# Layer 1's first value groups behind layer 0's last output halves, and the fourth gate group last

## The diff under test

Of the first pair's groups ten instead of sixteen are placed in the last chunk of layer 0. The next six, value groups 1 to 6, go into the first slots behind its last output half, around the two last transposes. In the list of groups the fourth gate group (`('g', 3)`) moves from the eighteenth to the last place, for every pair; scores wait for all groups but that one. For the first pair it is projected after three scores, ahead of the first sums, and evicted after two products.

```diff
 GROUPS = ([('k', n) for n in range(3)] + [('g', n) for n in range(3)] + [('q', n) for n in range(3)] + [('v', m) for m in range(7)]
-          + [('v', 7), ('g', 3), ('q', 3), ('k', 3), ('k', 4), ('v', 8)])
+          + [('v', 7), ('q', 3), ('k', 3), ('k', 4), ('v', 8), ('g', 3)])
 NG = len(GROUPS)
 NEARLY = 16
+WITH_OUTPUTS = 10
@@ main_items
     elif it == NCH - 1:
-        for k in range(NEARLY):
+        for k in range(WITH_OUTPUTS):
             slots[5 + k].append(('P', k))
     else:
-        for k in range(NEARLY, NG):
+        for k, s in zip(range(WITH_OUTPUTS, NEARLY), [0, 0, 1, 1, 3, 3]):
+            slots[s].append(('P', k))
+        for k in range(NEARLY, NG - 1):
             slots[5 + k - NEARLY].append(('P', k))
@@ scores
-                pe.wait_ge(s_ev, NG * (c + 1))
+                pe.wait_ge(s_ev, NG * (c + 1) - 1)
@@ pe_program
             for g in range(3):
                 scores(g)
+            for hf in range(2):
+                project(0, NG - 1, hf, 7)
             for g in range(8 * NS):
@@ dve_program
             product(0)
             product(1)
+            evict(0, NG - 1, 7)
```

## The computation

```python
def stick_breaking_mixer(h, w_in, w_out):
    q, k, v, g = _split(h @ w_in, SB_SPLITS)
    o = stick_breaking_attention(q.reshape(shp), k.reshape(shp), v.reshape(shp))
    return (o.reshape(b, l, SB_WIDTH) * jax.nn.silu(g)) @ w_out
# inside the attention, per block of queries:
        log_beta = jax.nn.log_sigmoid(z)
        log_1m = jnp.where(valid, jax.nn.log_sigmoid(-z), 0.0)
        after = lax.cumsum(log_1m, axis=3, reverse=True) - log_1m
        a = jnp.where(valid, jnp.exp(log_beta + after), 0.0)
# around each layer:
            y = stick_breaking_mixer(rms_norm(h, sb_pre_norm[i]), sb_w_in[i], sb_w_out[i])
            h = h + rms_norm(y, sb_post_norm[i])
```

## Where the time went without the edit

| what | before |
|---|---|
| median of 3 runs | 1335.67 us (1334.96 to 1335.82) |
| the profiled execution's own time | 1332.9 us |
| its span, slowest core | 1331.0 us |
| TensorE matmul busy | 1115.4 us (84%) |
| VectorE busy | 925.1 us (69%) |
| ScalarE busy | 922.6 us (69%) |
| GpSimd busy | 590.8 us (44%) |
| TensorE at line 671 waiting for VectorE line 1385 | 17.4 us, 6 times |
| TensorE at line 889 waiting for VectorE line 1314 | 3.0 us, 8 times |
| 620 to 700 us: matmul, VectorE, ScalarE busy of 80 us | 72.10, 74.28, 70.74 |

### Profiler output for the unedited kernel

One profiled execution on the slowest core, in us unless ns is written; L12 is line 12 of the kernel. 1 busy time (PEld: TensorE's weight loads), 2 busy tenths in 40 slices (PEclk: granted clock), 3 DMA queues, 4 the chain that ended last, 5 costly groups with the idle time before them and its releaser, 6 DMA issues.

```text
span 1331.0 us, 27145 instructions; the slowest of 8 cores (1327.6 to 1331.0 us)
## 1 busy us (share of the span) xinstructions
PE 1115.4 (84%) x8496; PEld 504.4 (38%) x8496; DVE 925.1 (69%) x1212; ACT 922.6 (69%) x1487; POOL 590.8 (44%) x556
## 2 busy tenths in 40 slices
PE   2678986887887896788998999899889989987797
PEld 1333442343444353234343343343343433432243
DVE  2453465455455343699998998999999989989833
ACT  2757363355354432898988988988989889889833
POOL 2000152062051412565565555655655555555556
PEclk9898998999989897899999999999999999989799
DMA  9971731330334624220020200200200200050023
GB/s 197 190 124 33 164 109 35 107 116 16 106 112 85 175 56 127 48 33 1 1 33 1 33 1 1 33 2 1 33 2 1 33 1 1 2 169 23 1 95 158
DMA packets 58233, 82.02 MB, mean 62 GB/s; under 512 B 15568, under 2 KB 44496, under 8 KB 58096
## 3 DMA queue, kind: packets, MB, share of 16 engines
q1 hardware_dynamic: 40640, 61.06, 15.5%
q0 software_dynamic: 17456, 19.24, 10.0%
HBM read 70.04 MB, written 20.45 MB: 68 GB/s over the span
## 4 chain that ended last, share of the span: by engine, by line
PE 43%; ACT 19%; DVE 17%; issue 14%; POOL 5%; DMA 1%; ACTq 1%; DVEq 0%; POOLq 0%; SPq 0%
PE ps L681 9%; DVE arena L1427 6%; PE ps L850 5%; PE ps L843 5%; ACT ps L1183 4%; ACT arena L1168 4%; ACT arena L1177 3%; PE ps L827 3%; PE ps L937 3%; PE ps L949 3%; PE ps L926 2%; POOL arena L656 2%; PE ps L903 2%; DVE arena L1289 2%; DVE arena L1417 2%
## 5 line engine op out<-in xcount | busy, mean ns | idle before, releaser
L636 POOL TENSOR_TENSOR arena<-arena 128x512 f32<-128x512 f32 (+1 forms) x296 | 372.7, 1259 | 320.2 <-DVE arena L1417 243.7
L1427 DVE TENSOR_TENSOR arena<-arena,ps 128x1024 bf16<-128x1024 f32 (+1 forms) x296 | 355.5, 1201 | 16.9 <-ACT ps L1183 13.9
L1168 ACT ACTIVATE arena<-ps 128x1024 f32<-128x1024 f32 x288 | 293.0, 1017 | 0.7 <-PE ps L909 0.7
L1417 DVE SCALAR_TENSOR_TENSOR arena<-arena 128x512 f32<-128x512 f32 (+1 forms) x296 | 229.4, 775 | 39.7 <-ACT arena L1168 34.7
L1183 ACT ACTIVATE ps<-ps 128x512 f32<-128x512 f32 (+1 forms) x296 | 171.0, 578 | 80.7 <-PE ps L926 45.5
L850 PE MATMUL ps<-arena 128*128 128x512 bf16 (+1 forms) x832 | 200.0, 366 | 1.8
L681 PE MATMUL ps<-arena 128*128 128x512 bf16 (+3 forms) x840 | 174.0, 355 | 28.2 <-DVE arena L1280 11.4
L1177 ACT ACTIVATE arena<-arena 128x512 bf16<-128x512 f32 x288 | 179.5, 623 | 0.5 <-POOL arena L636 0.4
L949 PE MATMUL ps<-arena 128*64 128x256 bf16 x1152 | 134.0, 293 | 25.3 <-DVE arena L1427 16.8
L926 PE MATMUL ps<-arena 128*128 128x512 bf16 x288 | 113.0, 392 | 23.8 <-ACT arena L1177 23.6
L681 PEld LDWEIGHTS ps<-arena 128*128 128x128 bf16 x840 | 83.2, 102 | 109.0 <-issue 48.8
(11 more groups left out here) (132 smaller groups left out, 1390.6 us busy)
## 6 DMA issues: line engine op xcount, KB each, us to landing
arena<-x SPq DMA_DIRECT2D x32, 512.0 KB, 6.8
arena<-w POOLq DMA_DIRECT2D x13, 1024.0 KB, 11.2
hd<-arena SPq DMA_DIRECT2D x17, 512.0 KB, 2.8
arena<-hd SPq DMA_DIRECT2D x16, 512.0 KB, 11.0
out<-arena SPq DMA_DIRECT2D x16, 512.0 KB, 2.7
arena<-arena SPq DMA_DIRECT2D x32, 135.0 KB, 4.1
arena<-wout POOLq DMA_DIRECT2D x2, 2048.0 KB, 29.7
x1d<-arena SPq DMA_DIRECT2D x12, 256.0 KB, 3.0
```

Source lines behind the costliest of these rows:

```text
L636: e.tensor_tensor(out=sx[g % 2][0:p, :, 0:w], in0=e_sb[g % 4][0:p, :, 0, 0:w], in1=e_sb[g % 4][0:p, :, 1, 0:w], op=ALU.add).then_inc(s_s, 1)
L1168: e.activation(out=e_sb[g % 4], in_=zs.rearrange('p (s r q) -> p s r q', s=2, r=2), func=AF.Exp).then_inc(s_e, 1)
L1417: e.scalar_tensor_tensor(out=eb[0:p, :, 1, 0:w], in0=eb[0:p, :, 0, 0:w], scalar=1.0, in1=eb[0:p, :, 1, 0:w], op0=ALU.add, op1=ALU.mult).th ...
L1427: e.tensor_tensor(out=out, in0=e_sb[g % 4][0:p, :, :, 0:w], in1=X.unsqueeze(2).to_broadcast([p, 2, 2, w]), op=ALU.mult).then_inc(s_a, 1)
```

## Forecast, written ahead of the run

The prediction took full TensorE before the hand-over, then the chain of norms and the projection block, as the bound. Terms -3.7 + 1.0 - 1.7 - 1.0 + 1.0 - 0.3 = -4.7 us gave 1331.0 us, range 1326.5 to 1335.3 us.

## Timing with the edit

Change in run time: -0.41%.

Over 19 executions each the changed kernel took 1329.5 us and the kernel before 1335.82 us (medians). In three executions of each kernel one die or both ran at a lower clock and took longer, so ratios here compare the means of the others (1329.6 against 1335.1 us): 0.9959 with a 95% interval of 0.9948 to 0.9970, that is 5.5 us faster (4.0 to 6.9). The forecast was 4.7 us.

The account below looks back on a forecast made before the run.

Parts of the forecast that it names:

- the full stretch: Before the hand-over, TensorE full: six value groups taken out, 5.1 us counted, about 3.7 us reaching the last block's norm.
- the pair changes: Seven pair changes: corner scores no longer wait 0.46 us, gate's work reaches ScalarE and VectorE later; 0.3 us gained in all.
- the clock: Critical projection block behind the chain: a busier TensorE may meet it at a higher clock; at most 2.2 us, 1.0 taken.
- the gate group's return: After three scores of the first pair: the gate group delays first sums and VectorE's third product by about 1.0 us.
- get past GpSimd's queue: Last block's norm: GpSimd's 2.49 us residual addition stands ahead, so about 3.7 of the 5.1 us reach it.
- the moved groups give back: Chain of norms: value groups' evictions and low-clock matmuls now lie in it; 0 to 2.4 us lost, 1.0 taken.
- the first term: Ahead of the hand-over: six value groups worth about 5.3 us of TensorE; VectorE's scalings then end it, so 5.1 us.
- The gate group: Critical projection block: loses 8 of its 32 matmuls, 1.7 us; return after three scores costs about 1.0 us.
- the way to a slower kernel: Pair ends: gate's eviction and ScalarE operations delay the next corner step 1.2 us seven times; 1339.7 us; slower 0.05.

## Afterwards

### Why the prediction was right, and where its steps were off

The change made the kernel 5.5 us faster (4.0 to 6.9), where 4.7 us were forecast. **The main cause is the hand-over between the layers: layer 1's first scores start 5.8 us sooner, 32.46 instead of 38.22 us behind value group 0, the last one that the change leaves in place (median of the eight cores, as all such times here).** That is the sum of three terms of 1.9, 2.2 and 1.7 us, and no single one of them. That the sum of the forecast came so near is in part luck: two of its terms were too favourable, by 0.8 us (the full stretch) and 0.5 us (the pair changes), and two not favourable enough, by 1.2 us (the clock) and 1.0 us (the gate group's return).

**The full stretch.** The forecast was that six value groups taken from ahead of and between the last output halves of layer 0 let the last half end 5.1 us sooner, that 3.7 us of it get past GpSimd's queue, and that the moved groups give back 1.0 us, net 2.7 us. The halves ended 4.5 us sooner (10.50 against 14.97), and the projection block started 1.9 us sooner (25.29 against 27.14). The mechanism was right, its size too large, and most of the miss is in the first term: the halves now wait 1.06 us for VectorE before they start, where the forecast allowed 0.2 us. The loss past the halves was 2.6 us in all, near the 2.4 us forecast. Of it 1.4 us is GpSimd's residual addition of 2.5 us ahead of the last block's norm: that norm step started just as the addition ended, 2.35 us behind the end of the last half and not 0.98 us. The remaining 1.2 us go with VectorE, which does the last block's scaling behind an eviction that waits for a value group at the low clock (3.57 us for a pair of groups that took 1.95 us at full clock). With the moved groups cut to an eighth of their matmuls the block started 0.8 us sooner still, which prices their TensorE work there.

**The clock in the block.** Forecast 1.0 us, at most 2.2; measured 2.2 us. Before, TensorE was busy for 2.02 of the 10 us ahead of the block, at a granted clock of 0.54, and the block began with a group of 1.86 us; now it is busy for 7.52 us at 0.68 (1.2 GHz is 0.50 and 2.4 GHz is 1.00), and the block begins at full clock with 1.05 us. From the block's start to the scores it took 11.1 us before and 7.2 us after, of which the gate group is 1.7. This term was undersized, and two kernels show that it is the moved work that does it (work cut means two of sixteen matmuls left in each of the six groups): with that work cut in the gap the block was back at 1.87 us and the scores 1.0 us later than in the changed kernel, and with that work cut in its old place the block was at 1.86 us and the scores only 2.9 us sooner than before, against 4.0 us with the groups moved and all their work done. In the time of the slowest core those last two kernels are not told apart (ratios 0.9985 and 0.9982 to the kernel before). The Trainium skill, page "TensorE: Matmul & The Clock Gate", Part 1, says that the throttled clock is the default and activity releases it; by that rule, the trace agrees: the 10 us with 2.02 us of work had 0.54 and those with 7.52 us had 0.68.

**The gate group.** Put behind the first three scores, it was forecast to take 1.7 us out of the block and to lose 1.0 us again by holding up the first sums. The first half was right: 1.7 us. The step that failed is the second: nothing was lost. The first sums did start later, 7.10 us behind the first scores instead of 4.88, but ScalarE's fourth exponential of sums (the fourth tile) came 17.1 us behind the scores, against 17.2 before. TensorE was kept busy for 2.83 us where it had waited 0.98 us for ScalarE, and did not fall to the low clock behind it (1.00 from 532 us on, where it had 0.54 from 536.5 to 543.5 us), so that four matmuls of the next projections took 1.03 instead of 1.91 us. With this group alone put back ahead of the scores, the fourth tile came 2.2 us later and the kernel's ratio to the one before was 0.9982 instead of 0.9959 (the two timed in different sessions; by the traces 2.4 us).

**The pair changes.** A gain of 0.3 us in all was forecast; measured was a loss of 0.2 us, the sum of larger parts that cancel. The timelines of core 3 before, and of the changed kernel, at the end of the second pair:

```profile
715.68 0.35 PE L850 MATMUL ps<-arena 128*128 128x16 bf16 x8
...
718.31 1.87 PE L843 MATMUL ps<-arena 128*8 128x128 bf16 x16
```

```profile
705.53 0.35 PE L853 MATMUL ps<-arena 128*128 128x16 bf16 x8
...
707.99 1.06 PE L846 MATMUL ps<-arena 128*8 128x128 bf16 x16
```

On this core TensorE fell to the low clock there in four of seven pair changes before, and never after; each is worth 1.2 us (that step took 3.8 instead of 2.6 us). Against it stands ScalarE in the first steps of a pair, changed kernel on core 3:

```profile
716.59 0.58 ACT L1188 ACTIVATE ps<-ps 128x512 f32<-128x512 f32 x1 [0.20 <-PE ps L929]
717.08 0.62 ACT L1160 ACTIVATE arena<-arena 128x512 f32<-128x512 f32 x1
...
719.02 0.60 ACT L1188 ACTIVATE ps<-ps 128x512 f32<-128x512 f32 x1
719.54 0.62 ACT L1162 ACTIVATE arena<-arena 128x512 f32<-128x512 f32 x1
```

Lines 1160 and 1162 are two of the gate's three operations, now in the steps around the pair change: the first two steps of a pair take 2.6 and 2.6 us where they took 1.9 and 2.1. That is the mechanism that the forecast named as the way to a slower kernel, and it is real, 1.2 us a pair, but it does not come alone. The five steps of a pair in which the gate's work had been got shorter by 1.1 us (from 12.9 to 11.8). With the clock up all the way, pairs 2 to 7 took 90.6 to 91.3 us before and 91.2 to 91.5 us after; with a low clock at the end they took 91.8 to 92.3. The last pair, which has no projections to do for a next one, took 78.9 to 79.3 us instead of 76.8 to 78.1, most of it in its first two steps. From the fourth tile to the last it took 714.7 us before and 714.9 us after. The corner scores' wait for the last eviction, 0.46 us at the second pair, is gone; what that gave is not told apart from the rest.

**What was not foreseen** is how far the typical core and the slowest, which sets the time, can part. With the value groups moved and the gate left early, the typical core was 6.9 us faster than before, but the slowest only 2.5: from value group 0 to the last tile its cores took 760.1 to 767.8 us. Between its fastest and its slowest core about half of the difference is the low clock at pair changes, met once by the one and four times by the other; the rest lies mostly in the first and the last pair. With the gate late as well, all cores took 763.6 to 765.0 us. So the late gate in the later pairs costs the typical core and evens out the cores; in the time of the slowest core two kernels that differ mainly in this order (values moved and the gate early, or late but ahead of the first scores) had the same ratio, 0.9982. Alone, moving the values gave 2.4 us (0.8 to 3.9) and moving the gate 1.1 us (from 0.3 slower to 2.3 faster), together 5.5 us; these intervals are too wide to say whether the parts do more together than apart. That the late gate goes with the steady clock is shown (low clock in 0 of 224 pair changes in four kernels with it, in 86 of 224 in four without); why the early order lets the clock fall is not, and a guess that a heavy group in the last place would hold it up was refuted (33 of 56).

### What to carry to other kernels

Where a matrix engine is full ahead of a chain of dependent small steps and idle within it, work that the chain doesn't need can be worth more inside the chain than outside it: here it cost 0.8 us in the chain and gave back 1.8 us in the block behind it, which the engine now met at full clock. Keep its evictions out of the queues of the engines that do the chain's steps, where each piece can still hold a step up. Filler between a first product and the engine that digests it was free here. And where a launch is timed by its slowest core, look at the spread over the cores as well as at the typical one: an order that was 3.6 us dearer on the typical core lost nothing on the slowest, where it was nearly the same on every core.

### What the runs showed of the hardware that was not expected

Less work gave no more speed: with 84 matmuls of 128 columns left out in the gap, the block behind it took 1.87 + 4.79 us instead of 1.05 + 3.80, and the kernel was not faster (ratio 0.9966 against 0.9959).

Cores that run the same program on equal shapes differ in the same execution: before, value group 8 took 1.87 us in four of seven pairs on five cores, in three on a sixth and in none on two, with a distance to the last tile of 770.1 to 771.0, 767.1 and 766.5 to 766.8 us.
